# Swapping two copies between ScalarE and VectorE in a hybrid decoder layer

**Profile.** How to read it: one execution, slowest core, us unless ns; L and a number is a source line. 1 busy time by engine, 2 the same in 40 slices (tenths; PEclk the granted TensorE clock), 3 DMA queues, 4 the chain that set the end, 5 groups by cost and what they waited for, 6 DMA issues and landing times.

```text
span 1421.6 us, 18565 instructions; the slowest of 8 cores (1409.9 to 1421.6 us)
## 1 busy us (share of the span) xinstructions
PE 1026.6 (72%) x6008; PEld 508.2 (36%) x6008; DVE 870.3 (61%) x1224; ACT 701.7 (49%) x820; POOL 473.0 (33%) x457
## 2 busy tenths in 40 slices
PE   0516467169768977897878968897789769977865
PEld 0503224044334533353335423442344334523422
DVE  1673412875867476946695577657665768476812
ACT  2504362145465546554566536654655465546421
POOL 3000001402426233533344242524262425233335
PEclk9757779569989999899889988998899989988898
DMA  7703100411421224032404141304222330233005
GB/s 170 186 24 104 30 0 8 64 60 45 145 108 38 97 104 149 1 104 89 157 7 134 45 143 65 104 25 140 88 64 71 119 133 31 75 119 119 1 15 192
DMA packets 38894, 119.95 MB, mean 84 GB/s; under 512 B 7744, under 2 KB 9984, under 8 KB 38800
## 3 DMA queue, kind: packets, MB, share of 16 engines
q1 hardware_dynamic: 33760, 106.65, 22.6%
q10 hardware_dynamic: 2304, 8.39, 2.3%
q0 software_dynamic: 2736, 3.74, 1.7%
HBM read 88.50 MB, written 33.55 MB: 86 GB/s over the span
## 4 chain that ended last, share of the span: by engine, by line
DVE 38%; PE 32%; issue 13%; ACT 7%; POOL 5%; DMA 2%; DVEq 1%; SPq 1%; POOLq 0%; ACTq 0%
PE ps_all L1168 14%; DVE late L733 7%; DVE late L749 4%; PE ps_all L1162 4%; DVE late L634 4%; PE ps_all L1147 4%; DVE late L750 4%; DVE SA L784 3%; PE ps_all L1332 3%; DVE yaT L773 3%; ACT Up L463 2%; DVE late L784 2%; DVE late L763 2%; POOL late L1032 2%; DVE late L752 2%
## 5 line engine op out<-in xcount | busy, mean ns | idle before, releaser
L1168 PE MATMUL ps_all<-hT,wi 128*128 128x512 bf16 x1664 | 400.1, 399 | 3.7 <-ACT Up L463 3.2
L1332 PE MATMUL ps_all<-late,Gt 128*128 128x512 bf16 x1024 | 257.6, 401 | 48.2 <-DVE late L763 44.8
L1168 PEld LDWEIGHTS ps_all<-hT,wi 128*128 128x128 bf16 x1664 | 165.3, 102 | 212.4 <-issue 47.9
L1032 POOL TENSOR_TENSOR late<-late 128x1024 f32<-128x1024 f32 x64 | 150.4, 2349 | 155.7 <-DVE late L763 148.8
L1332 PEld LDWEIGHTS ps_all<-late,Gt 128*128 128x128 bf16 x1024 | 98.2, 102 | 184.9 <-issue 90.1
L763 DVE SCALAR_TENSOR_TENSOR late<-ps_all,st_out,gpost 128x1024 f32<-128x1024 f32 x64 | 81.7, 1277 | 105.8 <-POOL st_out L1026 105.3
L677 DVE TENSOR_SCALAR hb<-xn,st_in 128x1024 bf16<-128x1024 f32 x72 | 74.6, 1040 | 87.9 <-POOL st_in L1011 66.4
L463 ACT ACTIVATE Up<-ps_all 128x1024 bf16<-128x1024 f32 x24 | 112.2, 4822 | 18.1 <-PE ps_all L1168 18.1
L1044 POOL TENSOR_TENSOR Gt<-yaT,PT 128x1024 bf16<-128x1024 bf16 x16 | 38.9, 2432 | 241.0 <-ACT PT L474 215.5
L1008 POOL TENSOR_SCALAR st_in<-st_in 128x1 f32<-128x1 f32 x72 | 27.8, 386 | 273.7 <-ACT late L391 145.4
L784 DVE TENSOR_TENSOR_SCAN SA<-Up 96x1040 f32<-96x1040 bf16 (+1 forms) x32 | 76.5, 2390 | 61.5 <-ACT Up L463 57.1
(11 more groups left out here) (125 smaller groups left out, 1624.8 us busy)
## 6 DMA issues: line engine op xcount, KB each, us to landing
xn<-x SPq DMA_DIRECT2D x64, 512.0 KB, 4.1
late<-x SPq DMA_DIRECT2D x64, 512.0 KB, 3.6
out<-late SPq DMA_DIRECT2D x64, 512.0 KB, 2.7
Gt<-w_in ACTq DMA_DIRECT2D x16, 512.0 KB, 7.5
xn<-mem SPq DMA_DIRECT2D x8, 512.0 KB, 5.7
late<-w_out POOLq DMA_DIRECT2D x8, 256.0 KB, 7.7
wkv<-w_kv POOLq DMA_DIRECT2D x8, 128.0 KB, 16.1
wg<-w_glu POOLq DMA_DIRECT2D x3, 192.0 KB, 8.7
```

The costliest lines, as they stand in the source:

```text
L1032: e.tensor_tensor(out=xr[j % 2].v(), in0=xr[j % 2].v(), in1=t1f.v(), op=ALU.add).then_inc(o_add.sem, 1)
L1168: ins = e.matmul(bank.v([[1, 512]], off=512 * h), lhsT=wi.v([[1, 128]], off=dc * 2048 + col), rhs=hT.v([[1, 512]], off=dc * 1024 + 512 * h ...
L1332: ins = e.matmul(bank.v([[1, 512]], off=512 * h), lhsT=Gt.v([[1, 128]], off=c * 1024 + j * 128), rhs=wo.v([[1, 512]], off=c * 1024 + 512 * ...
```

**Old kernel.**

| | us |
|---|---|
| median of 3 runs | 1428.39 |
| lowest, highest | 1422.57, 1439.57 |
| profiled execution, its own time | 1423.12 |
| profiled execution, span of the slowest core | 1421.6 |
| spans of the 8 cores | 1409.9 to 1421.6 |

**Computes.**

```python
h = rmsnorm(x, g_pre)                      # x: (32, 2048, 1024) float32
proj = h @ w_in                            # 1024 -> 2048
val, gate = proj[..., :1024], proj[..., 1024:]
u_pool, u_ssm, q = val[..., :384], val[..., 384:768], val[..., 768:]
y_pool = pool_mixer(u_pool)                # causal window means, minus identity
y_ssm = s5_mixer(u_ssm)                    # complex diagonal scan, GELU, GLU
y_att = memory_attention(q, mem)           # 4 heads into 256 memory tokens
y = concatenate([y_pool, y_ssm, y_att], -1) * silu(gate)
out = x + rmsnorm(y @ w_out, g_post)
```

**Modification.** The scaling of a front (`h_scale`) goes from VectorE to ScalarE, as an activation with a scale. The copy of a transposed block (`hT_copy`) goes from ScalarE to VectorE. Each takes a place in the fixed order of its new engine; the semaphores and buffers are the same. On ScalarE the two scalings ahead stand right behind the three squares ahead.

```diff
@@ scalar_program
-            def hT_copy(n, j):
-                e.wait_ge(fr_t.sem, fr_t.at("x", n, j))
-                e.activation(out=hT.v([[1024, 8], [1, 128]], off=j * 128), in_=tr[j % 2].v([[128, 8], [1, 128]]),
-                             func=AF.Copy).then_inc(hT_cp.sem, 1)
+            def h_scale(front):
+                q = fpos[front]
+                e.wait_ge(fr_r.sem, fr_r.at(*front))
+                if q >= 2:
+                    e.wait_ge(fr_t.sem, fr_t.at(*fronts[q - 2]))
+                e.activation(out=hb[q % 2].v(), in_=xn[q % 3].v(), func=AF.Copy,
+                             scale=st_in.v([[1, 1]], off=4 * (q % 3) + 2)).then_inc(fr_h.sem, 1)
...
             def square_ahead(n):
                 q = fpos["x", n, 7] + 1 if n > 0 else 10
                 for k in range(3):
                     square(fronts[q + k])
+                for k in range(2):
+                    h_scale(fronts[q + k])
...
                 if i == 0:
                     square(("x", n, 1))
                     square(("x", n, 2))
+                    h_scale(("x", n, 0))
+                    h_scale(("x", n, 1))
                     kT_copy(b)
                 for j in range(8):
-                    hT_copy(n, j)
+                    if j + 2 < 8:
+                        h_scale(("x", n, j + 2))
                     if 1 <= j <= 6:
                         glu_tanh(n - 1, j - 1)
@@ vector_program
-            def h_scale(front):
-                q = fpos[front]
-                e.wait_ge(fr_r.sem, fr_r.at(*front))
-                if q >= 2:
-                    e.wait_ge(fr_t.sem, fr_t.at(*fronts[q - 2]))
-                e.tensor_scalar(out=hb[q % 2].v(), in0=xn[q % 3].v(), scalar1=st_in.v([[1, 1]], off=4 * (q % 3) + 2),
-                                scalar2=None, op0=ALU.mult).then_inc(fr_h.sem, 1)
+            def hT_copy(n, j):
+                e.wait_ge(fr_t.sem, fr_t.at("x", n, j))
+                e.tensor_copy(out=hT.v([[1024, 8], [1, 128]], off=j * 128),
+                              in_=tr[j % 2].v([[128, 8], [1, 128]])).then_inc(hT_cp.sem, 1)
...
-            def ahead(n):
-                q = fpos["x", n, 7] + 1 if n > 0 else 10
-                h_scale(fronts[q])
-                h_scale(fronts[q + 1])
...
             for n in range(1, N):
                 if tiles[n][1] == 0:
                     mem_copy(tiles[n][0])
-                    h_scale(("x", n, 0))
-                    h_scale(("x", n, 1))
                     V_copy(tiles[n][0])
                 for j in range(8):
-                    if j + 2 < 8:
-                        h_scale(("x", n, j + 2))
+                    hT_copy(n, j)
...
                 window_sum(n, 2)
-                if n + 1 < N:
-                    ahead(n)
```

More of the change, by code:

```diff
@@ L500, in scalar_program @@
                 square(("x", 0, j))
+            h_scale(("x", 0, 0))
+            h_scale(("x", 0, 1))
             def fold_copy(dc):
@@ L521, in scalar_program @@
             for j in range(8):
-                hT_copy(0, j)
+                if j + 2 < 8:
+                    h_scale(("x", 0, j + 2))
                 if j + 3 < 8:
@@ L535, in scalar_program @@
             square(("m", 0, 1))
+            h_scale(("m", 0, 0))
+            h_scale(("m", 0, 1))
             kT_copy(0)
@@ L828, in vector_program @@
             e.wait_ge(vset.sem, cnt[0])
-            h_scale(("x", 0, 0))
-            h_scale(("x", 0, 1))
             for k in range(2, 9):
@@ L904, in vector_program @@
             for j in range(8):
-                if j + 2 < 8:
-                    h_scale(("x", 0, j + 2))
+                hT_copy(0, j)
                 if j == 0:
@@ L913, in vector_program @@
             u_copy(0, 7)
-            h_scale(("m", 0, 0))
-            h_scale(("m", 0, 1))
             cl_tables(0)
@@ L944, in vector_program @@
                                 scalar1=0.5, scalar2=None, op0=ALU.mult).then_inc(wo_scaled.sem, 1)
-            def ahead(n):
-                q = fpos["x", n, 7] + 1 if n > 0 else 10
-                h_scale(fronts[q])
-                h_scale(fronts[q + 1])
-            if N > 1:
-                ahead(0)
             for n in range(1, N):
```

**After the run.** New time over old: 1.0189, so slower.

| | before | after |
|---|---|---|
| median, us | 1426.02 (4 runs: the three above and one more) | 1453.59 (4 runs) |
| lowest, highest, us | 1422.57, 1439.57 | 1448.29, 1479.38 |
| profiled execution: its time, and the span of its slowest core, us | 1423.12, 1421.6 | 1449.56, 1448.0 |
| mean span of its 8 cores, us | 1416.3 | 1440.1 |

The kernel became slower: ratio of after to before 1.0189, 95% interval 1.0122 to 1.0256.

What follows compares the result with a forecast made beforehand. The prediction took TensorE's wait for the SiLU to bound the gate stretch and ScalarE's loop through GpSimd's factor the transposing stretch; 22 us and 7 us sum to 29 us more, forecast 1456 us, range 1434 to 1478.

Steps and rivals of the forecast that it cites:

- The gate stretch: Around a tile's last gate chunk on TensorE: that chunk starts about 3.1 us later in seven of eight tiles, 22 us.
- The transposing stretch: Transposes of a tile's row blocks: ScalarE's 3.8 us loop replaces a 3.51 us step; 1 us lost per tile, 7 us.
- The scaling's own time: On ScalarE, per row block: a scaling of about 1.05 us, as the square, replaces a copy of about 1.02 us.
- The strongest way to the other side: Transposing steps: ScalarE never waits for GpSimd, step falls from 3.51 to 3.2 us, giving 1412 us; faster by over 1%: 0.07.

**Why the prediction was right.**

The forecast was 1456 us, 2% slower; the kernel became slower by a ratio of 1.0189 (1.0122 to 1.0256), from 1426.02 to 1453.59 us. The main cause is the one forecast: on ScalarE, which runs its instructions in order, the two scalings for the next tile wait for factors from GpSimd, and behind them stand the GELU and the SiLU that TensorE's last gate chunk needs; in each of six tiles the stretch with these chunks became 3.3 us longer.

- **The gate stretch, forecast as 3.1 us in each of seven tiles.** The stretch from a tile's first scores to the next tile's transposes grew by 3.3 us, from 108.6 to 111.9 us, in six tiles (20 us); in the first tile it grew by 1.2 us only, for there the squares and the scalings ahead stand behind that SiLU anyway, which the forecast of seven tiles passed over. With the two scalings moved behind that SiLU, and nothing else changed, it was 108.7 us and the kernel took 1423.66 us, no more than before (ratio 1.0002). With two extra scalings of the same size added in the old place, but with no factor to wait for, the kernel took 1426.97 us and the stretch 109.3 us: the work costs some 0.5 us a tile, and most of the 3.3 us is the wait. The factors come late while VectorE runs the scans of the pooling mixer: an operation of GpSimd that takes 0.55 us elsewhere took 2.56 us there. In the kernel before it took as long, but TensorE did not wait for it: the scalings stood behind those scans in VectorE's own queue. That the scans hold GpSimd up is read from the traces; no run took them away.
- **The transposing stretch (a tile's first transposes to its q projection), forecast as a loop of 3.8 us and 1 us lost per tile.** The loop was right: square, GpSimd's factor, scaling and tanh take 3.86 us in the trace, against 3.51 us a step before. The sum was mis-sized. The forecast let the last steps win time back; they didn't: in the mean of the tiles the step into the eighth row block took 3.8 to 3.9 us, where it had taken 3.21 us. A tile lost 2.0 us (with memory tokens 1.0 us, since there 1.1 us were won ahead of the third row block), 11 us in all instead of 7. With the scalings in the loop freed of the factor the step was 3.21 us, and the kernel, which leaves that factor out of its output, took 1417.86 us.
- **The first tile, not in the forecast at all.** It looked at two stretches, in which VectorE is not the limit, and took the first tile to be like them. There VectorE builds tables, and the scalings in its queue had waited for GpSimd in front of them, 11.43 us at one place, or had run late behind them, which held up the next loads. With the swap made in the first tile alone the kernel took 1414.69 us, 0.9948 of before, and the first scores came 12.1 us earlier, 5.3 of them won before the first q projection. This gain of about 11 us up to the first scores hides about a third of what the other two cost.
- **The scaling's own time** was taken from the square, 1.05 us; it took 1.15 us. That is without weight here.

So the mechanism of the main cost was right, but that the total came out so near is in part luck: a gain of 11 us was missing, and 4 us of loss in the transposing and 3 us elsewhere were missing too. The forecast was 22 + 7 = 29 us. By the mean span of the cores it was 23.8 us: 20 + 11 + 1 in the stretches named, 11 won at the start, and some 3 us elsewhere, most of it behind the last tile's first scores, where two cores had a lower clock. By the times of the slowest core it is 27 us (with an interval from 17 to 37); the 3 us between the mean and the slowest core are not assigned.

The strongest way to the other side, a transposing step of 3.2 us because ScalarE need not wait, exists: it is what the kernel without the factor in the loop does (its step is 3.21 us). It needs GpSimd's factor earlier than the order of ScalarE's work lets it come.

**What to carry to other kernels.**

When an operation moves to another engine, look at what it waits for and at what stands behind it in the new engine's queue, more than at its duration: a wait costs what is queued behind it, and the same wait can be harmless on one engine and decide on another. Where an engine starts a round trip (its square, another engine's factor, its own scaling), put independent work between the two ends, as moving the scalings behind the SiLU did. And a swap can help in one phase and hurt in another: cut the span at landmarks and sum by phases before judging the whole, since here one part alone was worth 0.5% the other way.

**What the runs showed of the hardware.**

GpSimd's tiny operations stretch while VectorE scans. In the kernel after, GpSimd and VectorE in the gate stretch (the two scans, of 96 and of 32 partitions, in one line):

```profile
749.92 2.32 POOL L1001 TENSOR_SCALAR st_in<-st_in 128x1 f32<-128x1 f32 x1 [1.32 <-ACT late L391]
752.39 2.56 POOL L1004 TENSOR_TENSOR st_in<-st_in,small 128x1 f32<-128x1 f32 x1
```

```profile
749.94 4.67 DVE L794 TENSOR_TENSOR_SCAN SA<-Up 96x1040 f32<-96x1040 bf16 x2
```

Operations of 128 x 1 elements that take 0.19 and 0.55 us in the transposing stretch took 2.32 and 2.56 us, each about as long as one of the two scans (4.67 us for both). Over the eight cores the 48 second operations that met such a scan took 2.45 to 2.56 us, the other 528 a median of 0.55 us; in the kernel before it is the same, with 2.37 to 2.56 us. The Trainium skill, page "SBUF — State Buffer", section "Who interferes with whom", says that a VectorE instruction with two SBUF inputs contends with a GpSimd instruction that reads SBUF, since its second input comes through the read interface that the two share, and calls the shared port pair "an exclusive lock"; the trace agrees with that for these scans, whose inputs both lie in SBUF.

A scaling by a per-row factor took 1.148 us on ScalarE (median), 0.10 us more than the square of the same tile without one. The Trainium skill, page "ScalarE: Activation LUTs", section "What ACT_TABLE_LOAD costs", says that each 128 x 1 pointer operand adds about 93 ns; the trace agrees.

VectorE copies a transposed block of 128 x 1024 bf16 out of PSUM in 0.685 us, where ScalarE had taken 1.017 us; the gain was of no use in the transposing stretch, since this copy waited on ScalarE's loop and did not set its step.
